# Every other weight item's block sums on GpSimd in place of VectorE

**Profiler page.** One profiled execution on the slowest core, in us unless ns is written; L12 is line 12 of the kernel. 1 busy time (PEld: TensorE's weight loads), 2 busy tenths in 40 slices (PEclk: granted clock), 3 DMA queues, 4 the chain that ended last, 5 costly groups with the idle time before them and its releaser, 6 DMA issues.

```text
span 2657.6 us, 33402 instructions; the slowest of 8 cores (2630.4 to 2657.6 us)
## 1 busy us (share of the span) xinstructions
PE 2404.7 (90%) x12232; PEld 1133.4 (43%) x12232; DVE 1700.5 (64%) x2765; ACT 999.6 (38%) x1836; POOL 586.1 (22%) x826
## 2 busy tenths in 40 slices
PE   4995768798999999999999999979899999999998
PEld 2442533333434444444444447434344444444443
DVE  2478764587557566657637987357756766666664
ACT  3551740344134325324426635024424423533441
POOL 3444000432022032013017980023200001001001
PEclk9998889899999999999999998989999999999999
DMA  8995389997777687577598653888775565456345
GB/s 178 204 191 98 72 253 316 241 226 167 261 211 240 222 236 236 204 254 225 202 270 196 181 129 112 280 290 148 175 245 202 192 224 204 176 209 236 139 173 190
DMA packets 236035, 545.36 MB, mean 205 GB/s; under 512 B 26464, under 2 KB 154720, under 8 KB 228320
## 3 DMA queue, kind: packets, MB, share of 16 engines
q1 hardware_dynamic: 164624, 495.46, 56.2%
q0 software_dynamic: 71248, 47.76, 13.8%
HBM read 450.65 MB, written 140.25 MB: 222 GB/s over the span
## 4 chain that ended last, share of the span: by engine, by line
PE 67%; DVE 14%; DMA 9%; POOL 4%; issue 3%; SPq 2%; ACT 1%; DVEq 0%; POOLq 0%; ACTq 0%
PE ps L173 67%; DVE sb_G L173 5%; DVE sb_X L173 4%; SPq L183 2%; DMA xres<-sb_X 1%; DMA sb_w_in<-ev_w_in 1%; DMA sb_slot<-wds 1%; POOL sb_vrs L173 1%; DVE sb_yTp L173 1%; DVE sb_hTs L173 1%; POOL sb_vn L173 1%; DVE sb_hb L173 1%; DMA sb_xo<-x 1%; POOL sb_vt L173 1%; DMA xres<-sb_xo 1%
## 5 line engine op out<-in xcount | busy, mean ns | idle before, releaser
L173 PE MATMUL ps<-sb_hTs,sb_slot 128*128 128x512 bf16 x4592 | 1029.1, 383 | 60.7 <-DVE sb_X L173 29.3
L173 DVE TENSOR_TENSOR sb_X<-sb_X,ps 128x512 f32<-128x512 f32 x752 | 508.1, 685 | 594.6 <-PE ps L173 578.7
L173 PEld LDWEIGHTS ps<-sb_hTs,sb_slot 128*128 128x128 bf16 x4592 | 445.0, 99 | 639.4 <-issue 56.7
L173 ACT ACTIVATE sb_X<-ps 128x512 f32<-128x512 f32 x616 | 367.2, 596 | 594.5 <-PE ps L173 583.2
L173 PE MATMUL ps<-sb_slot,sb_G 128*128 128x512 bf16 x2464 | 549.3, 382 | 12.7 <-DVE sb_X L173 6.7
L173 PEld LDWEIGHTS ps<-sb_slot,sb_G 128*128 128x128 bf16 x2464 | 239.8, 98 | 296.9 <-DVE sb_X L173 9.2
L173 POOL TENSOR_SCALAR sb_rs<-sb_ss 128x1 f32<-128x1 f32 x128 | 47.0, 367 | 1175.6 <-ACT sb_hb L173 994.6
L173 PE MATMUL ps<-sb_hT,sb_w_in 128*128 128x512 bf16 x1024 | 237.2, 385 | 37.5 <-DVE sb_ucm L173 25.0
L173 DVE TENSOR_TENSOR sb_G<-sb_X 128x512 bf16<-128x512 f32 x264 | 188.8, 715 | 9.1
L173 DVE TENSOR_TENSOR sb_G<-sb_G 128x512 bf16<-128x512 bf16 (+1 forms) x372 | 179.0, 482 | 12.6
L173 DVE SCALAR_TENSOR_TENSOR sb_hb<-sb_xin,sb_rs,sb_gain 128x1024 bf16<-128x1024 f32 x112 | 150.8, 1347 | 44.4 <-POOL sb_rs L173 44.4
(11 more groups left out here) (119 smaller groups left out, 2240.5 us busy)
## 6 DMA issues: line engine op xcount, KB each, us to landing
sb_slot<-gud SPq DMA_DIRECT2D x130, 896.0 KB, 7.5
sb_slot<-wds SPq DMA_DIRECT2D x56, 1408.0 KB, 8.4
sb_xin<-xres SPq DMA_DIRECT2D x80, 512.0 KB, 5.8
xres<-sb_xo SPq DMA_DIRECT2D x64, 512.0 KB, 8.8
sb_X<-xres SPq DMA_DIRECT2D x64, 512.0 KB, 9.9
sb_xin<-x SPq DMA_DIRECT2D x32, 512.0 KB, 6.9
sb_xo<-x SPq DMA_DIRECT2D x32, 512.0 KB, 8.8
xres<-sb_X SPq DMA_DIRECT2D x32, 512.0 KB, 11.7
```

The source lines that it names most:

```text
L173: op = operation(*args, **kw)
```

**Starting point.**

| what | before |
| --- | --- |
| time, median of three runs | 2662.79 us |
| the profiled execution | 2658.98 us |
| span of its slowest core | 2657.6 us |
| TensorE busy | 2404.7 us (90%) |
| VectorE busy | 1700.5 us (64%) |
| ScalarE busy | 999.6 us (38%) |
| GpSimd busy | 586.1 us (22%) |
| TensorE's share of the chain that ended last | 67% |
| VectorE's share of that chain | 14% |
| GpSimd's share of that chain | 4% |

**Computes.**

```python
def swiglu(h, w_gate, w_up, w_down):
    return (jax.nn.silu(h @ w_gate) * (h @ w_up)) @ w_down

for l in range(DEPTH):
    h = rmsnorm(x, mix_norm_g[l])
    x = x + mixer(h, ...)
    h = rmsnorm(x, ffn_norm_g[l])
    x = x + swiglu(h, w_gate[l], w_up[l], w_down[l])
return rmsnorm(x, final_norm_g)
```

**Change tried.** For even `n`, GpSimd makes the four block sums of item `n`, in its own queue at the same group as VectorE did; VectorE makes those of odd `n` as before. TensorE and the store of the item wait for GpSimd's event in place of VectorE's. To make room for the new event, `vln` shares a semaphore with a norm gain, and the loads of `twiddle` are counted with those of `dft`.

```diff
-        self.vln = dma("vln")
+        self.vln = self.gain[1]
...
-        self.twiddle = dma("twiddle")
...
+        self.wsum_p = event("wsum_p")
...
+def by_pool(n):
+
+    return n % 2 == 0
...
         def sum_store(n):
             a, it = AT[n], STREAM[n]
-            sp.wait_ge(E.wsum, (l, n))
+            sp.wait_ge(E.wsum_p if by_pool(n) else E.wsum, (l, n))
...
+        def weight_sums(n):
+
+            a = AT[n]
+            if STREAM[n][0] == "s":
+                v = B.single(a).rearrange("p (k s n) -> p k s n", k=1, n=512)
+            else:
+                v = B.weights(a)
+            pool.wait_ge(E.raw[a], (l, n))
+            for i, (o, x, y, op) in enumerate(SUM_GU):
+                if i:
+                    pool.wait_ge(E.wsum_p, (l, n, i - 1))
+                tensor_tensor(out=v[:, :, o], in0=v[:, :, x], in1=v[:, :, y], op=op
+                              ).then_inc(*E.wsum_p.up((l, n, i) if i < 3 else (l, n)))
+
         for st in range(NST):
             for g in range(NJ + 1):
                 for n in STREAM_AT.get(("gu", st, g), ()):
                     if made_inline(l, n):
                         load_inline(l, n)
+                if st == 0 and (g % 2 == 1 or g >= 20):
+                    n = g // 2 + 1 if g < 20 else g - 9
+                    if made_inline(l, n) and by_pool(n):
+                        weight_sums(n)
...
             if made_inline(l, n):
-                pe.wait_ge(E.wsum, (l, n))
+                pe.wait_ge(E.wsum_p if by_pool(n) else E.wsum, (l, n))
...
                 if st == 0 and (g % 2 == 1 or g >= 20):
                     n = g // 2 + 1 if g < 20 else g - 9
-                    if made_inline(l, n):
+                    if made_inline(l, n) and not by_pool(n):
                         weight_sums(n)
```

More of the change, by code:

```diff
@@ L830, in sp_program @@
     sp.wait_ge(E.dn, (0, 3, "P5", 3))
-    dma(out=B.vln[:], in_=T["od_vln"]).then_inc(*E.vln.up(0))
+    dma(out=B.vln[:], in_=T["od_vln"]).then_inc(*E.vln.up("vln"))
     s = 12
@@ L1098, in v_affine @@
         if t == 0:
-            pool.wait_ge(E.vln, 0)
+            pool.wait_ge(E.vln, "vln")
         pool.wait_ge(E.vc, (t, 3))
@@ L1111, in pool_program @@
     for i in range(2):
-        dma(out=B.gcs[:, i], in_=T["gcs"][:, i]).then_inc(*E.twiddle.up(0))
+        dma(out=B.gcs[:, i], in_=T["gcs"][:, i]).then_inc(*E.dft.up(0))
     s = 12
@@ L1570, in f_z @@
         if (h, b0) == (0, 0):
-            pe.wait_ge(E.twiddle, 0)
+            pe.wait_ge(E.dft, 0)
         for y in (b0, b0 + 2):
```

**Estimate beforehand.** The prediction took TensorE to bound both layers' first chunks, with VectorE close behind. It added 31 us of TensorE waits to 2662.8 us and took off 12 us returned: 2682 us, within 2668 to 2694 us.

**Outcome.** The kernel now needs 1.4% more time.

The kernel now takes 2699.2 us against 2663.56 us before on the same chip: a ratio of 1.0135, 95% interval 1.0115 to 1.0155, or about 36 us more.

A forecast was written before the change was run, and what follows sets the result against it.

The forecast's parts named there:

- TensorE's clock: In the first chunks: the prediction had no term for slower matmuls after TensorE's waits, counting each wait at its own length.
- The waits for GpSimd: In both layers' first chunks: TensorE waits for late item sums, 20 us in layer 0 and 11 us in layer 1.
- The return of 12 us from a lighter VectorE: In both first chunks: taking half its sums from VectorE may return 6 us of idle TensorE time per layer.
- The other side: GpSimd's 1,024-element sum hardly over 1234 ns: 10 us waiting, up to 18 us returned, 2655 us; over 0.2% faster: chance 0.07.

**Why the prediction was right in direction and too small.**

**The cause.** The kernel became 36 us slower mainly because GpSimd finishes the sums of items 2, 8 and 10 too late, and TensorE stands still for them: 21.4 us in layer 0's first chunk and 11.9 us in layer 1's, 33.3 us in all. With only those three items on GpSimd the kernel took 1.27% longer than before the change, with all five 1.35%. By the gate and up part of the two first chunks the share is smaller: on the profiled cores it became 30.3 us longer with the three items and 44.2 us with all five. What should have paid part of this back hardly came: while GpSimd sums, VectorE's instructions that read two tiles in SBUF are held up. And TensorE's clock fell in its waits, which the forecast did not count.

**The waits for GpSimd: right.** The prediction put them together from the length of a load in GpSimd's queue, the length of four chained sums and the groups left until TensorE wants the item, and got 20 us in layer 0 and 11 us in layer 1. Measured were 21.4 and 11.9 us, at items 2 (9.6 us), 8 (8.4 us) and 10 (3.4 us); items 4 and 6 cost TensorE no wait for GpSimd, where 2 us were forecast for item 6. The estimate of 2.47 us for a 1,024-element sum, twice that of 512 elements, was near the 2.30 us measured.

**The return of 12 us from a lighter VectorE: this step failed.** It counted VectorE's 36 sums as gone from VectorE's time and put nothing down for what GpSimd's sums do to VectorE's other work. TensorE's waits for VectorE in the two chunks together went from 26.4 to 25.2 us: 1.2 us came back. With only items 2, 8 and 10 on GpSimd they were 17.8 us, with only items 4 and 6 they were 36.2 us: the sums of items 4 and 6 took away what the others gave. VectorE's busy time rose by 17 us although it lost 22.7 us of sums, so its other work became some 40 us longer. The item sums that it kept in one of the buffers went from 690 to 1148 ns; eight sums in a row took 10.07 us where they had taken 4.58 us, and TensorE then waited 7.6 us for VectorE. With VectorE keeping all its sums and GpSimd making 16 more that nothing used, the kernel took 1.04% longer, 28 us, and VectorE's item sums rose to 968 and 1048 ns. With GpSimd filling zeros in the same places for longer, they stayed at 690 ns. So GpSimd's reading of SBUF holds up VectorE's instructions with two SBUF operands, and a sum moved from VectorE to GpSimd is not gone from VectorE's time.

The Trainium skill, in SBUF — State Buffer, section "Who interferes with whom", gives this as a rule: a VectorE instruction with two SBUF inputs contends with a GpSimd instruction that reads SBUF, not with one that only writes it. It calls the ports that the two share an exclusive lock. The traces agree with the rule: VectorE's forms with one operand in PSUM stay within 1 ns of 680 and 685 ns in every run. The longest held-up sum in layer 0's first chunk of the run with unused sums took 2545 ns in place of 690 ns, so it lost 1.9 us, less than the length of one GpSimd sum there (2307 ns).

**TensorE's clock: this term was put at nothing, without a reason.** The prediction counted a wait of TensorE at its own length. Its matmuls took 12.5 us more in the two chunks with the same work, as the granted clock went from 0.98 to 0.89 in layer 0 and 0.94 in layer 1. After each of its waits of 7.6 us and more in layer 0 it runs at half speed, 1.2 in place of 2.4 GHz, for 4.5 to 5 us. Windows after the change, behind the wait for item 2 and behind the wait for VectorE, each with the stretch that follows (window and length in us, busy time and number of matmuls first; granted clock in the third column from the right):

```profile
543.40:548.40 5.00, 5.00 (x12) 1.75 (x13) 0.61 (x2) 1.19 (x2) 0.00 (x0) 0.50 0.88 360
548.40:555.00 6.60, 6.60 (x31) 2.99 (x30) 5.18 (x9) 2.31 (x4) 2.22 (x4) 0.97 0.13 10
565.00:569.50 4.50, 4.46 (x12) 1.61 (x13) 0.69 (x1) 1.75 (x3) 2.88 (x2) 0.53 1.04 302
569.50:575.00 5.50, 5.50 (x27) 2.53 (x26) 2.67 (x4) 2.72 (x5) 0.00 (x0) 1.00 1.08 330
```

Twelve matmuls in 5 us, then 31 in 6.6 us, at which rate twelve take 2.6 us: such a wait costs some 2 us more than its own length. The Trainium skill (TensorE: Matmul & The Clock Gate, section "The HAM clock gate") gives the same two levels for an idle and a busy array, and the trace agrees with them.

**The sum.** The prediction had 31 us of waits less 12 us returned, 19 us. Measured in the chunks were 33.3 us of waits, 1.2 us returned and 12.5 us of slower matmuls, 44.6 us, against 44.2 us by which the chunks became longer. So the return is 10.8 us short of the forecast, and the clock adds 12.5 us. Some 8 us of the 44 do not show in the spans of the profiled executions (36.5 us): the one after the change began layer 0's first chunk 2.7 us earlier and was 5.7 us shorter behind layer 1's, with 0.7 us lost in between. Why is not shown.

**The other side.** The prediction's case for a faster kernel, 2655 us, needed a GpSimd sum of 1,024 elements at hardly more than 1234 ns; it took 2300 ns. Sums in time would not have been enough: with the same sums placed early enough that TensorE never waited for GpSimd, the kernel was still 0.76% slower than before the change, and with only the two items on GpSimd that had time to spare, 0.34%. Making the sums early wins back 16 us and not 33 us: TensorE's waits for VectorE in the two chunks are then 44.2 us, where they were 25.2 us with the late sums. That TensorE's stops for the late items had given VectorE time to catch up fits these numbers, but no run shows it by itself.

**What to carry to other kernels.**

Work moved to an engine with a queue of its own is to be timed from its place in that queue to the instruction that wants it, with every load ahead of it; that gave each wait here to within some 2 us. Before counting what the relieved engine gives back, look at what both read: here the sums moved to GpSimd relieved VectorE of 22.7 us and made its other work some 40 us longer. And to every new wait of TensorE of several microseconds, add the slower matmuls behind it, some 2 us each here.

**What the runs showed of the hardware that was not expected.**

Sixteen GpSimd sums, 36.9 us in all, none of them waited for by TensorE, made the kernel 28 us slower, three quarters of their own length. Memsets of 42.9 us in the same places left VectorE's sums at 690 ns. Where TensorE stood still for GpSimd's sums (items 2, 8 and 10 alone), its waits for VectorE fell by 8.6 us; with items 4 and 6 alone they rose by 9.8 us.
